# Moving the memory key/value projection of a decoder layer from the mixing block into the delta rule

## The chip, the cores and the metric

One Trainium2 chip, one core. The metric is the device time of one execution in microseconds (us), taken as the median of several runs. A profile shows one execution: TensorE (PE, with its weight loads as PEld), VectorE (DVE), ScalarE (ACT), GpSimd (POOL), and the DMA queues that SyncE (SP) and GpSimd issue on.

## The reference, cut to what matters

One decoder layer over a prompt of 1024 tokens and eight sample sequences of four tokens, model width 1024. Three mixers run on the normed input (a convolution, a gated delta rule, a sparse attention), are gated and summed; cross attention to a memory of 256 rows follows, and a squared-relu MLP. The part that is moved:

```python
mem_kv = jnp.stack([mem_prompt @ w_xk[l], mem_prompt @ w_xv[l]], axis=2).reshape(Bp, N_MEM, 2, X_HEADS, X_DH)
xp = xp + cross_attn(rmsnorm(xp, norm_x[l]), mem_kv[:, :, 0], mem_kv[:, :, 1], w_xq[l], w_xo[l])
```

`mem_prompt` is an input of 256 x 1024, the two weights are 1024 x 1024, and `mem_kv` is also an output. The product depends on inputs alone, so it may stand anywhere ahead of the cross attention. The delta rule goes through the prompt in chunks and carries a 128 x 128 state per head:

```python
v_new = vw_i - jnp.einsum('bhck,bhkv->bhcv', kcd_i, S)
S = S * jnp.exp(g_end)[..., None, None] + jnp.einsum('bhck,bhcv->bhkv', k_i * jnp.exp(g_end[..., None] - g_i)[..., None], v_new)
```

## The kernel before, in words

The layer runs in stages, each with its own block of instruction streams; a barrier and a clearing of semaphores stands between them: input projections (`mixer_inputs`), `delta_rule`, `sparse`, `mix_and_query`, `cross`, `output_and_mlp`. Within a stage each engine has its order written out by hand, and semaphores tie them.

**The mixing block** (`mix_and_query`) goes through a list of weight tiles: branch 0 to 7 (half of 1024 input rows each, 4 chunks of 128), 16 tiles "mem" (8 chunks), branch 8 to 23, 8 tiles "out", 8 tiles "query". Each product is done in three passes over values split in a rounded high part and a low rest (fp32r): high x high, low x high, high x low (L2657 to L2661). A branch tile is 4 chunks x 3 passes x 3 column pieces of 352; a mem tile is 8 chunks x 3 passes of 256 columns. `WeightRing` feeds the weights: SP loads a tile into one of two raw buffers, ScalarE rounds it (L143), GpSimd takes the rest (L147), TensorE multiplies; a round for tile i waits for the product of tile i - 2. SP's load of tile i waits for the rest of tile i - 2 (L136). Results go through two PSUM halves; the product of entry e waits until entry e - 2 has been copied out. In a branch tile VectorE multiplies the result by a gate (aux, 528 KB loaded by SP a tile ahead) and adds it to x (L2774, L2776). The split of the branch inputs (`high_of_branch`, `low_of_branch`) for branches 16 to 23 is done during mem tiles 2, 5, 8 and 11; it overwrites a buffer that branches 0 to 7 read. The memory itself is loaded at the start of the stage, after two low halves are done (L2602, L2603), and split into high and low during branch 4; mem results are copied by VectorE and stored by SP. Near the end of the stage the stored keys and values are read back from HBM for the cross attention.

**The delta rule** goes through 8 tiles of 128 tokens (t), with 4 heads side by side. A tile inverts a triangular matrix in levels 0 to 6: `level_y` and `level_xy` are groups of small TensorE matmuls (32x32 up to level 4, then 64x64), after each of which ScalarE (`keep_y`) or VectorE (`level_x`) turns the result into the next operand. Between the levels TensorE's order puts other work: preparations of tile t + 1 (`row_of`, `kk_of`, `kq_of`, `kt_of`, `vt_of`), the state chain of tile t - 1 (`decayed_keys`, `new_values`, `state_step`, `output`), and eight `compress` calls of 32 matmuls each over cached pages. The pages (4 of 128 KB per compress) come through a ring of six slots: SP loads two of each four, GpSimd the other two, each waiting for the compress of six steps before. SP's order in a tile is: queries/keys/values of tile t + 2 (768 KB), eight pairs of pages with an HBM-to-HBM spreading of bias rows after every second one (L785), in four tiles 512 KB of the prompt's keys and values (L819), and the gate of the next tile (256 KB, L779). After tile 7 comes the sample tail: the same steps for the 32 sample tokens (`sample_keys`, `sample_values`, `sample_output`, `sample_state`, `sample_turn`), on a state of 2 MB that SP loads near the start of the stage (L801). All 8 PSUM banks are named: PA, PB, L0, L1, CB, R0, R1, O; R0 holds the new values, R1 the decayed keys and the state's increment, and both are used once more for spreading the norms at the end.

The cross attention's scores (L2335) are plain fp32 products of 128x128 by 128x256, of which each appears as two matmul instructions in the trace.

Of the kernel before, what the change touches and what calls it, by code (L numbers as in the profile page):

```python
# [22 lines left out]
P = 128  # L23
# [649 lines left out]
def delta_rule(nc, t_dram, u, by_tile, by_token, ones, ident, norm_g, out, state_out, state_s_out, spread, pages, kct, vc, conv, spill, kv, kvp, early, space):  # L673
# [11 lines left out]
    with ExitStack() as ctx:  # L685
# [15 lines left out]
        cmp_w, page_ring, k_rows = S("cmp_w", [P, STEPS, 2, C]), S("page_ring", [P, RING, 4, 2 * PAGE]), S("k_rows", [P, P])  # L701
        state_s, xts, zs = S("state_s", [P, NB, H, P]), S("xts", [P, H, P]), S("zs", [P, H, NS])
# [10 lines left out]
        PA, PB, L0, L1, CB, R0, R1, O = range(8)  # L713
# [27 lines left out]
            "prompt_in", "early_zeroed", "early_made", "blocks_ready", "cmp_ready", "columns_ready", "tile_rows_mm", "rows_rounded", "rows_split", "picks_ready"))  # L741
        NL = LV + 2
# [4 lines left out]
        root_bank = lambda t: O if t < EARLY else (O, R0, R1)[t - EARLY]  # L747
# [22 lines left out]
        def _(sp):  # L770
# [30 lines left out]
            sp.dma_start(state_s[:, :, :, :], t_dram["state_gdn"]).then_inc(state_in, 16)  # L801
# [7 lines left out]
            for t in range(NT):  # L809
                if t + 2 < NT:  # L810
                    load(t + 2)
                for step in range(t * STEPS + RING, min((t + 1) * STEPS + RING, NB * STEPS)):
# [14 lines left out]
            for h in range(H):  # L827
                sp.wait_ge(updated, h + 1)
                sp.dma_start(state_s_out[:, :, h, :], state_s[:, :, h, :]).then_inc(sent, 16)
            sp.wait_ge(sent, 16 * (2 + H))  # L830
            sp.wait_ge(early_in, 16 * 7)
            sp.wait_ge(prompt_in, 16 * 4)

        @block.tensor
        def _(pe):
# [15 lines left out]
            def beta_of_row(t):  # L851
# [63 lines left out]
            def spread_root(t):  # L915
                pe.wait_ge(norm_ready, 1 if t < EARLY else 2)
                if t < EARLY:
                    pe.wait_ge(mean_ready, NT - 2 if t < 2 else NT - 1)
                    if t:
                        pe.wait_ge(normed, t)  # L920
                else:
                    pe.wait_ge(scaled, 1)
                for h in range(H):
# [45 lines left out]
            def decayed_keys(t):  # L969
# [3 lines left out]
                for h in range(H):  # L973
                    last = mm(full(R1)[:, h, :], kbg[:, t % 2, h, :], xt[:, h, :], start=True, stop=True)
                last.then_inc(kcd_mm, 1)

            def new_values(t):
                pe.wait_ge(vb_ready, t + 1)
                pe.wait_ge(kcd_ready, t + 1)
                for h in range(H):  # L980
                    mm(full(R0)[:, h, :], xt[:, h, :], vb[:, t % 2, h, :], start=True, stop=False)
                    last = mm(full(R0)[:, h, :], kcd[:, h, :], state[:, h, :], start=False, stop=True)
                last.then_inc(p1_mm, 1)

            def state_step(t):
                pe.wait_ge(vn_ready, t + 1)
                for h in range(H):
                    last = mm(full(R1)[:, h, :], kd[:, t % 2, h, :], vn[:, h, :], start=True, stop=True)
# [13 lines left out]
            def sample_keys():  # L1002
# [4 lines left out]
                for h in range(H):  # L1007
                    last = mm(full(R1)[:, h, :], kbg[:, t % 2, h, :], xts[:, h, :], start=True, stop=True)
                last.then_inc(kcd_mm, 1)

            def sample_values():
# [4 lines left out]
                for h in range(H):  # L1016
                    mm(full(R0)[:, h, :], xts[:, h, :], vb[:, t % 2, h, :], start=True, stop=False)
                    for m in range(2):
                        for q in range(B):
                            last = mm(full(R0)[blk(q), h, :], kcdm[:, m, h, blk(q)], state_s[:, m * B + q, h, :],  # L1020
# [55 lines left out]
            for t in range(NT):  # L1076
                behind = t >= 1
                level_y(t, 0)
# [16 lines left out]
                kk_of(t + 1)  # L1095
                level_y(t, 3)
                compress(t, 1)
                level_xy(t, 3)
                if t == NT - 1:
                    spread_root(1)  # L1100
                kq_of(t + 1)
                level_y(t, 4)
# [7 lines left out]
                compress(t, 4)  # L1110
                compress(t, 5)
                level_xy(t, 5)
                if behind:
                    output(t - 1)
                level_y(t, 6)
                vt_of(t + 1)
                compress(t, 6)
                compress(t, 7)
                level_xy(t, 6)
            level_y(NT, 0)  # L1120
# [15 lines left out]
            for h in range(2):  # L1136
                sample_state(h)
            sample_turn()
# [6 lines left out]
        def _(act):  # L1145
# [41 lines left out]
            def keep_keys(t):  # L1187
                act.wait_ge(kcd_mm, t + 1)
                if t < NT:
                    act.activation(kcd[:, :, :], full(R1), ACT.Copy, scale=-1.0).then_inc(kcd_ready, 1)  # L1190
                else:
                    act.wait_ge(zeroed, 4)
                    for m in range(2):
                        mine = slice(m * TS, (m + 1) * TS)
                        act.activation(padded(kcdm[:, m, :, :])[:, :, :, mine], padded(full(R1))[:, :, :, mine], ACT.Copy, scale=-1.0
                                       ).then_inc(kcdm_ready, 1)

            def keep_values(t):
                act.wait_ge(p1_mm, t + 1)
                act.activation(vn[:, :, :], full(R0), ACT.Copy).then_inc(vn_ready, 1)  # L1200
# [21 lines left out]

            for d in range(B):
# [10 lines left out]
            for t in range(NT):  # L1234
                behind = t >= 1
                row_decay(t + 1)
                keep_y(t, 1)
# [9 lines left out]
                keep_y(t, 4)  # L1247
                keep_y(t, 5)
# [7 lines left out]
            keep_past(NT - 1)  # L1256
            keep_y(NT, 1)
# [11 lines left out]
            roots(EARLY, NT + 1 - EARLY, NT + 1)  # L1269

# [61 lines left out]
        def _(dve):  # L1332
# [81 lines left out]
            def update(t):  # L1414
# [3 lines left out]
                for h in range(H):  # L1418
                    last = V.scalar_tensor_tensor(out=state[:, h, :], in0=state[:, h, :], scalar=end[:, t % 2, h:h + 1],
                                                  in1=full(R1)[:, h, :], op0=ALU.mult, op1=ALU.add)  # L1420
# [1818 lines left out]
```

## Time and profile before

| | us |
|---|---|
| median of three runs | 2771.37 |
| lowest, highest | 2763.08, 2772.17 |
| span of the profiled execution | 2765.6 |
| TensorE busy | 2623.4 (95%) |
| VectorE busy | 1292.0 (47%) |
| ScalarE busy | 859.8 (31%) |
| GpSimd busy | 701.6 (25%) |
| mean granted TensorE clock | 0.970 |

The span runs from the first to the last instruction of one execution; the profile has no other time of its own for it, and the runs of the metric are other executions. The chain of waits, followed back from the last instruction, covers the MLP at the end of the program only (30% of the span), so stages before it have to be read from their own stretches. Busy TensorE counts instructions that overlap in its pipeline; the granted clock has two levels, 1.0 (2.4 GHz) and 0.5 (1.2 GHz), and a mean between them is a mix of both.

### The profile page before, as it was taken

To read this page: it belongs to the slowest core of one execution; us is meant where nothing else is said; L and a number is where in the kernel's file an instruction comes from. 1 tells how busy PE (TensorE), PEld (TensorE's weight loads), DVE (VectorE), ACT (ScalarE), POOL (GpSimd) and SP (SyncE) were. 2 spreads that over 40 slices of the span, in tenths; PEclk is the share of its full clock that TensorE was granted. 3 is DMA by queue.
4 is the path that set the end of the run, shared out by engine and by line. 5 is a ranking of instruction groups with operands and counts; after the bars stand their busy time and mean duration, and the time that the engine had idled before them with its cause. 6 is when DMAs were issued, how large, how long until landed. Compare 5 with 4: busy or idle time off the path is not lost. (4 is left out here: it accounts for less than half of the span.)

```text
span 2765.6 us, 53441 instructions
## 1 busy us (share of the span) xinstructions
PE 2623.4 (95%) x22226; PEld 2432.9 (88%) x22226; DVE 1292.0 (47%) x2186; ACT 859.8 (31%) x1606; POOL 701.6 (25%) x554
## 2 busy tenths in 40 slices
PE   8999999999888896999979999999999999999997
PEld 7999999998867774666678999988999999999996
DVE  6999989413134346556543443243233324224233
ACT  5333111112223334777743132043221120220222
POOL 2222222223144331122115224101522222222222
PEclk9999999999968897999999999999999999999998
DMA  5122363332286636445235441152111111111112
GB/s 189 47 69 55 101 108 93 94 93 78 71 281 217 217 126 222 138 150 166 93 144 180 134 162 47 61 198 92 46 46 47 46 46 46 45 42 45 46 46 71
DMA packets 149348, 290.38 MB, mean 105 GB/s; under 512 B 28356, under 2 KB 97160, under 8 KB 146354
## 3 DMA queue, kind: packets, MB, share of 16 engines
q1 hardware_dynamic: 137586, 255.49, 29.2%
q0 software_dynamic: 11520, 31.47, 3.6%
q8 instruction: 176, 2.88, 0.4%
q14 instruction: 66, 0.54, 0.1%
HBM read 245.94 MB, written 51.93 MB: 108 GB/s over the span
## 5 line engine op out<-in xcount | busy, mean ns | idle before, releaser
L147 POOL TENSOR_TENSOR mlp_w_low<-mlp_w_raw,mlp_w_high 128x1024 fp32r<-128x1024 f32 x72 | 173.6, 2411 | 649.4 <-ACT mlp_w_high L143 649.4
L373 PE MATMUL in_psum<-x_high,in_w_high 128*128 128x352 f32 x1416 | 266.1, 330 | 21.4 <-DVE x_low L568 11.4
L147 POOL TENSOR_TENSOR in_w_low<-in_w_raw,in_w_high 128x1024 fp32r<-128x1024 f32 x59 | 147.3, 2497 | 545.4 <-ACT in_w_high L143 545.4
L143 ACT ACTIVATE mlp_w_high<-mlp_w_raw 128x1024 fp32r<-128x1024 f32 x72 | 76.4, 1061 | 621.5 <-PE mlp_psum L2893 621.5
L2893 PE MATMUL mlp_psum<-mlp_in,mlp_w_high 128*128 128x352 f32 x1536 | 264.9, 324 | 0.0
L373 PEld LDWEIGHTS in_psum<-x_high,in_w_high 128*128 128x128 f32 x1416 | 236.9, 191 | 29.6 <-issue 15.1
L373 PE MATMUL in_psum<-x_low,in_w_high 128*128 128x352 f32 x1416 | 259.5, 325 | 0.0
L373 PE MATMUL in_psum<-x_high,in_w_low 128*128 128x352 f32 x1416 | 259.0, 324 | 0.0
L2893 PEld LDWEIGHTS mlp_psum<-mlp_in,mlp_w_high 128*128 128x128 f32 x1536 | 251.2, 189 | 0.2
L373 PEld LDWEIGHTS in_psum<-x_low,in_w_high 128*128 128x128 f32 x1416 | 235.5, 190 | 0.0
L373 PEld LDWEIGHTS in_psum<-x_high,in_w_low 128*128 128x128 f32 x1416 | 234.7, 189 | 0.0
L2661 PE MATMUL mix_psum<-branch_halves,mix_w_high 128*128 128x352 f32 x960 | 178.6, 326 | 11.8 <-DVE branch_halves L2746 8.6
L527 DVE SCALAR_TENSOR_TENSOR branches<-glu_prompt,conv_a_taps,branches 128x1024 f32<-128x1024 f32 x120 | 187.9, 1566 | 0.0
L147 POOL TENSOR_TENSOR mix_w_low<-mix_w_raw,mix_w_high 128x1024 fp32r<-128x1024 f32 (+1 forms) x56 | 110.4, 1972 | 304.5 <-ACT mix_w_high L143 304.5
L2893 PE MATMUL mlp_psum<-hidden_high,mlp_w_high 128*128 128x352 f32 x960 | 177.9, 324 | 1.8 <-PEq L86 1.8
L2893 PE MATMUL mlp_psum<-hidden_high,mlp_w_low 128*128 128x352 f32 x960 | 177.8, 324 | 0.0
L2893 PE MATMUL mlp_psum<-hidden_low,mlp_w_high 128*128 128x352 f32 x960 | 177.8, 324 | 0.0
L143 ACT ACTIVATE in_w_high<-in_w_raw 128x1024 fp32r<-128x1024 f32 x59 | 62.4, 1057 | 363.8 <-PE in_psum L373 348.4
L2661 PEld LDWEIGHTS mix_psum<-branch_halves,mix_w_high 128*128 128x128 f32 x960 | 160.5, 191 | 12.4 <-issue 12.2
L2893 PEld LDWEIGHTS mlp_psum<-hidden_high,mlp_w_high 128*128 128x128 f32 x960 | 159.0, 189 | 2.0 <-issue 2.0
L2893 PEld LDWEIGHTS mlp_psum<-hidden_high,mlp_w_low 128*128 128x128 f32 x960 | 159.2, 189 | 0.0
L2893 PEld LDWEIGHTS mlp_psum<-hidden_low,mlp_w_high 128*128 128x128 f32 x960 | 159.0, 189 | 0.0
(496 smaller groups left out, 4430.0 us busy)
## 6 DMA issues: line engine op xcount, KB each, us to landing
mlp_w_raw<-in_w_mlp SPq DMA_DIRECT2D x64, 512.0 KB, 3.5
in_w_raw<-in_w_in SPq DMA_DIRECT2D x59, 512.0 KB, 4.2
gdnp_page_ring<-in_cache_cmp POOLq DMA_DIRECT2D x128, 128.0 KB, 5.0
gdnp_page_ring<-in_cache_cmp SPq DMA_DIRECT2D x128, 128.0 KB, 5.5
u_scratch<-stage SPq DMA_DIRECT2D x28, 528.0 KB, 5.2
aux<-u_scratch SPq DMA_DIRECT2D x24, 528.0 KB, 4.0
nsa_ring<-in_cache_slc SPq DMA_DIRECT2D x90, 128.0 KB, 4.0
nsa_ring<-in_cache_slc POOLq DMA_DIRECT2D x70, 128.0 KB, 3.6
```

The costliest lines, as they stand in the source:

```text
L143: act.activation(self.high[:, i % 2, 0:k * P], self.raw[:, i % 2, 0:k * P], ACT.Copy).then_inc(self.rounded, 1)
L147: self.nc.gpsimd.tensor_tensor(self.low[:, i % 2, 0:k * P], self.raw[:, i % 2, 0:k * P], self.high[:, i % 2, 0:k * P].bitcast(F32), ALU.su ...
L373: return mm(psum[:, e % 2, n, 0:WN], w[:, i % 2, c * P:(c + 1) * P], a[:, c, n * WN:(n + 1) * WN], start=x == 0 and c == 0, stop=x == 2 an ...
L527: V.scalar_tensor_tensor(out=y, in0=src, scalar=w, in1=y, op0=ALU.mult, op1=ALU.add).then_inc(conv_chain, 1)
L2661: return mm(psum[:, e % 2, n, 0:cols.stop - cols.start], w[:, i % 2, c * P:(c + 1) * P], a(c)[:, cols], start=x == 0 and c == 0, stop=x == ...
L2893: return mm(psum[:, e % 2, n, 0:WN], w[:, i % 2, c * P:(c + 1) * P], a(c)[:, column(n)], start=x == 0 and c == 0, stop=x == 2 and c == CHU ...
```

## The change

The 16 mem tiles leave `mix_and_query`, with the load, the split and the store of the memory. `delta_rule` gets them: `mem_in` (the memory, 1 MB), two buffers `mem_w` of one weight tile each, two buffers `mem_out`. Each tile is done as 8 plain fp32 products of 256 columns into half of one PSUM bank (M). Tiles 1 to 7 take two each, as 16 units spread between the levels (`more`), the last two stand in the sample tail between `sample_state` 1 and `sample_turn` (`project(range(rest, ...))`). ScalarE copies the results (`keep_mem`), SP loads weights and stores results between its page loads. To free a bank, R0 and R1 become one, R; to free memory, the sample state takes the place of the page ring and is loaded after the last compress. In the mixing block the split for branches 16 to 23 moves into branches 8 to 11.

```diff
+            def load_mem(m):
+                if 0 <= m < MEM_TILES:
+                    if m >= 2:
+                        sp.wait_ge(mem_mm, m - 1)
+                    sp.dma_start(mem_w[:, m % 2, :], t_dram["w_mem"][m]).then_inc(mem_w_in[m % 2], 16)
+            def store_mem(m):
+                if 0 <= m < MEM_TILES:
+                    sp.wait_ge(mem_kept, m + 1)
+                    sp.dma_start(mem_dram[m], mem_out[:, m % 2, :]).then_inc(mem_stored[m % 2], 16)
...
+                if t == 0:
+                    sp.dma_start(mem_in[:, :, :], t_dram["mem"].rearrange("c p n -> p c n")).then_inc(mem_landed, 16)
+                for step in range(t * STEPS + RING, (t + 1) * STEPS + RING):
+                    k = step - t * STEPS - RING
+                    if k == 2:
+                        store_mem(2 * (t - MEM_FIRST) - 1)
+                        load_mem(2 * (t + 1 - MEM_FIRST) - 1)
+                    if k == 5:
+                        store_mem(2 * (t - MEM_FIRST))
+                        load_mem(2 * (t + 1 - MEM_FIRST))
+                    if step >= NB * STEPS:
+                        continue
                     load_pages(sp, step, (0, 1), pages_in)
...
+            sp.wait_ge(cmp_mm, NB * STEPS)
+            sp.dma_start(state_s[:, :, :, :], t_dram["state_gdn"]).then_inc(state_in, 16)
+            load_mem(MEM_TILES - 1)
+            store_mem(2 * (NT - MEM_FIRST) - 1)
...
+            def project(units):
+                for unit in units:
+                    m, c = divmod(unit, CHUNKS)
+                    if unit == 0:
+                        pe.wait_ge(mem_landed, 16)
+                    if c == 0:
+                        pe.wait_ge(mem_w_in[m % 2], 16 * (m // 2 + 1))
+                        if m:
+                            pe.wait_ge(mem_kept, m)
+                    last = mm(mem_bank(m), mem_w[:, m % 2, c * P:(c + 1) * P], mem_in[:, c, :], start=c == 0, stop=c == CHUNKS - 1)
+                    if c == CHUNKS - 1:
+                        last.then_inc(mem_mm, 1)
...
                     decayed_keys(t - 1)
                 if t == NT - 1:
                     spread_root(0)
+                more(0, 2)
                 level_xy(t, 1)
                 beta_of_row(t + 1)
                 compress(t, 0)
+                more(2)
...
                 compress(t, 2)
+                more(6, 2)
                 level_xy(t, 4)
                 kt_of(t + 1)
                 compress(t, 3)
+                more(8)
                 level_y(t, 5)
...
+            def keep_mem(m):
+                if 0 <= m < MEM_TILES:
+                    act.wait_ge(mem_mm, m + 1)
+                    if m >= 2:
+                        act.wait_ge(mem_stored[m % 2], 16 * (m // 2))
+                    act.activation(mem_out[:, m % 2, :], mem_bank(m), ACT.Copy).then_inc(mem_kept, 1)
...
-    order += [("mem", m, t["w_mem"][m], CHUNKS) for m in range(16)]
...
-            sp.wait_ge(branch_split, 2)
-            sp.dma_start(mem, t["mem"].rearrange("c p n -> p c n")).then_inc(mem_in, 16)
...
-                if kind == "mem" and c in (2, 5, 8, 11):
-                    high_of_branch(8 + (c - 2) // 3)
+                if kind == "branch" and 8 <= c < 12:
+                    high_of_branch(c)
```

The other units stand in the same way: 3 behind `kk_of`, 4 behind compress 1, 5 behind `kq_of`, 9 and 10 behind compress 4 and 5, 11 behind `output`, 12 and 13 behind compress 6 and 7, 14 and 15 at the end of the tile.

## Rows read from the trace of the kernel before

**Rows 1.** The page's busy times: engine, us, share of span, instructions.

```profile
PE 2623.4 (95%) x22226; PEld 2432.9 (88%) x22226; DVE 1292.0 (47%) x2186; ACT 859.8 (31%) x1606; POOL 701.6 (25%) x554
```

**Rows 2.** Windows, mixing block: us, busy by engine, PEclk, DMA share, GB/s.

```profile
1470.32:1527.49 57.17, 50.11 (x386) 46.95 (x385) 17.25 (x20) 20.42 (x20) 38.09 (x16) 1.00 0.61 186
1527.49:1562.43 34.94, 34.94 (x219) 34.94 (x218) 14.60 (x11) 3.79 (x6) 7.90 (x7) 1.00 0.45 136
```

**Rows 3.** Windows, delta rule: tiles 1 to 7, then tile 7.

```profile
809.05:1013.45 204.40, 186.81 (x4804) 155.41 (x4804) 87.65 (x270) 70.94 (x220) 74.83 (x116) 0.87 0.64 207
985.90:1013.45 27.55, 26.22 (x714) 22.80 (x714) 12.93 (x43) 11.83 (x34) 9.04 (x13) 1.00 0.49 160
```

**Rows 4.** Groups by line, mem products: count, busy us, mean ns, idle before.

```profile
L2661 PE MATMUL mix_psum<-spare_tiles,mix_w_high 128*128 128x256 f32 x256 | 34.0, 285 | 5.5 <-DVE branches L2785 2.1 <-ACT mix_w_high L143 2.0 <-DVE x L2767 1.5
```

**Rows 5.** Groups by line, VectorE in branch tiles, 1527 to 1600 us.

```profile
L2776 DVE TENSOR_TENSOR x<-x,x_square_sum 128x1056 f32<-128x1056 f32 x12 | 16.8, 1400 | 0.4
L2774 DVE TENSOR_TENSOR x_square_sum<-mix_psum,aux 128x1056 f32<-128x1056 f32 x12 | 15.1, 1258 | 37.8 <-DMA aux<-u_scratch 29.7 <-PE mix_psum L2661 8.1
```

**Rows 6.** Groups by line, VectorE's low halves, 1430 to 1545 us.

```profile
L2746 DVE TENSOR_TENSOR branch_halves<-branches,branch_halves 128x1056 fp32r<-128x1056 f32 x8 | 15.8, 1977 | 23.3 <-ACT branch_halves L2705 23.3
```

**Rows 7.** Timeline of SP and ScalarE, start of mixing: start, us, instruction.

```profile
1419.45 0.38 SPq L2603 DMA_DIRECT2D branches<-in_mem  x1
...
1433.02 0.63 ACT L143 ACTIVATE mix_w_high<-mix_w_raw 128x512 fp32r<-128x512 f32 x1 [13.90 <-DMA mix_w_raw<-in_w_branch]
```

**Rows 8.** Timeline of TensorE, third branch tile; in brackets idle before.

```profile
1433.79 2.43 PE L2661 MATMUL mix_psum<-branch_halves,mix_w_high 128*128 128x352 f32 x8 [3.21 <-ACT mix_w_high L143]
```

**Rows 9.** Windows, start of mixing.

```profile
1428.00:1432.00 4.00, 2.58 (x17) 2.29 (x15) 0.00 (x0) 0.00 (x0) 0.00 (x0) 1.00 0.99 338
```

**Rows 10.** Groups by line, the cross attention's fp32 scores.

```profile
L2335 PE MATMUL x_psum<-mem_keys,x_queries 128*128 128x256 f32 x128 | 33.8, 387 | 0.0
```

**Rows 11.** Timeline, cross attention.

```profile
1842.10 1.03 PE L2335 MATMUL x_psum<-mem_keys,x_queries 128*128 128x256 f32 x4
1842.30 0.38 ACT L2437 ACTIVATE hidden_high<-x_psum 128x256 fp32r<-128x256 f32 x1
...
1842.97 0.38 PE L2344 MATMUL x_psum<-ident,x_probs 128*128 128x128 f32 x2
```

**Rows 12.** Waits of TensorE, 806 to 1013.4 us: us, times, longest.

```profile
PE gdnp_psum L901 <- DMA gdnp_page_ring<-in_cache_cmp: 7.2, 5, 4.3
```

**Rows 13.** Windows of 5 us, start of the third tile.

```profile
860.00:865.00 5.00, 4.77 (x81) 4.11 (x82) 3.78 (x14) 2.04 (x6) 2.80 (x6) 1.00 0.64 195
870.00:875.00 5.00, 5.00 (x121) 3.79 (x120) 1.61 (x6) 1.61 (x4) 0.76 (x2) 0.50 0.71 250
```

**Rows 14.** Timeline of TensorE and SP in the third tile.

```profile
880.00 0.64 PE L901 MATMUL gdnp_psum<-gdnp_page_ring,gdnp_cmp_w 128*32 128x128 f32 x16
885.85 0.65 PE L901 MATMUL gdnp_psum<-gdnp_page_ring,gdnp_cmp_w 128*32 128x128 f32 x16
...
887.49 2.38 SPq L766 DMA_DIRECT2D gdnp_page_ring<-in_cache_cmp  x4
```

**Rows 15.** DMA issues: queue, count, KB each, median us to landing.

```profile
mix_w_raw<-in_w_mem SPq DMA_DIRECT2D x16, 512.0 KB, 3.8
...
gdnp_page_ring<-in_cache_cmp SPq DMA_DIRECT2D x128, 128.0 KB, 5.5
gdnp_z<-gate_by_tile SPq DMA_DIRECT2D x8, 256.0 KB, 14.0
kv_prompt<-out_kv SPq DMA_DIRECT2D x4, 512.0 KB, 9.5
```

**Rows 16.** Timeline of TensorE, sample tail.

```profile
1030.54 0.64 PE L1020 MATMUL gdnp_psum<-gdnp_state_s,gdnp_kcdm 128*32 128x128 f32 x16
...
1045.94 1.12 PE L1054 MATMUL gdnp_psum<-ident,gdnp_o 128*128 128x128 f32 x4 [5.95 <-DVE gdnp_o L1524]
1048.19 2.09 PE L1046 MATMUL gdnp_psum<-gdnp_vexp,gdnp_kd 32*128 32x256 f32 x16 [1.14 <-DVE gdnp_state_s L1531]
```

More of the change, by code:

```diff
@@ L670, in _, with delta_rule @@
                     pass
-def delta_rule(nc, t_dram, u, by_tile, by_token, ones, ident, norm_g, out, state_out, state_s_out, spread, pages, kct, vc, conv, spill, kv, kvp, early, space):
+def delta_rule(nc, t_dram, u, by_tile, by_token, ones, ident, norm_g, out, state_out, state_s_out, spread, pages, kct, vc, conv, spill, kv, kvp, early, space, mem_dram):
     H, C, LV = GH, 32, 5
@@ L829, in _ @@
                 sp.dma_start(state_s_out[:, :, h, :], state_s[:, :, h, :]).then_inc(sent, 16)
+            for m in range(2 * (NT - MEM_FIRST), MEM_TILES):
+                store_mem(m)
             sp.wait_ge(sent, 16 * (2 + H))
@@ L832, in _ @@
             sp.wait_ge(prompt_in, 16 * 4)
+            for s in range(2):
+                sp.wait_ge(mem_stored[s], 16 * (MEM_TILES // 2))
         @block.tensor
@@ L973, in decayed_keys @@
                 for h in range(H):
-                    last = mm(full(R1)[:, h, :], kbg[:, t % 2, h, :], xt[:, h, :], start=True, stop=True)
+                    last = mm(full(R)[:, h, :], kbg[:, t % 2, h, :], xt[:, h, :], start=True, stop=True)
                 last.then_inc(kcd_mm, 1)
@@ L980, in new_values @@
                 for h in range(H):
-                    mm(full(R0)[:, h, :], xt[:, h, :], vb[:, t % 2, h, :], start=True, stop=False)
-                    last = mm(full(R0)[:, h, :], kcd[:, h, :], state[:, h, :], start=False, stop=True)
+                    mm(full(R)[:, h, :], xt[:, h, :], vb[:, t % 2, h, :], start=True, stop=False)
+                    last = mm(full(R)[:, h, :], kcd[:, h, :], state[:, h, :], start=False, stop=True)
                 last.then_inc(p1_mm, 1)
@@ L987, in state_step @@
                 for h in range(H):
-                    last = mm(full(R1)[:, h, :], kd[:, t % 2, h, :], vn[:, h, :], start=True, stop=True)
+                    last = mm(full(R)[:, h, :], kd[:, t % 2, h, :], vn[:, h, :], start=True, stop=True)
                 last.then_inc(ds_mm, 1)
@@ L1007, in sample_keys @@
                 for h in range(H):
-                    last = mm(full(R1)[:, h, :], kbg[:, t % 2, h, :], xts[:, h, :], start=True, stop=True)
+                    last = mm(full(R)[:, h, :], kbg[:, t % 2, h, :], xts[:, h, :], start=True, stop=True)
                 last.then_inc(kcd_mm, 1)
@@ L1077, in _ @@
                 behind = t >= 1
+                at = 2 * CHUNKS * (t - MEM_FIRST)
+                more = (lambda k, n=1: project(range(at + k, at + k + n))) if t >= MEM_FIRST else (lambda k, n=1: None)
                 level_y(t, 0)
@@ L1095, in _ @@
                 kk_of(t + 1)
+                more(3)
                 level_y(t, 3)
                 compress(t, 1)
+                more(4)
                 level_xy(t, 3)
@@ L1101, in _ @@
                 kq_of(t + 1)
+                more(5)
                 level_y(t, 4)
@@ L1114, in _ @@
                     output(t - 1)
+                more(11)
                 level_y(t, 6)
@@ L1117, in _ @@
                 compress(t, 6)
+                more(12)
                 compress(t, 7)
+                more(13)
                 level_xy(t, 6)
+                more(14, 2)
+            rest = 2 * CHUNKS * (NT - MEM_FIRST)
             level_y(NT, 0)
@@ L1137, in _ @@
                 sample_state(h)
+            project(range(rest, MEM_TILES * CHUNKS))
             sample_turn()
@@ L1269, in _ @@
             roots(EARLY, NT + 1 - EARLY, NT + 1)
+            for m in range(2 * (NT - MEM_FIRST), MEM_TILES):
+                keep_mem(m)
         @block.gpsimd
@@ L2575, in mix_and_query @@
         x_in = [sem(f"x_in{s}") for s in range(4)]
-        mem_stored = [sem(f"mem_stored{s}") for s in range(4)]
         keys_in = sem("keys_in")
@@ L2659, in product @@
                 w, a = ((ring.high, high), (ring.high, low), (ring.low, high))[x]
[L2660 to L2661 removed]
+                cols = slice(n * WN, (n + 1) * WN)
+                return mm(psum[:, e % 2, n, 0:WN], w[:, i % 2, c * P:(c + 1) * P], a(c)[:, cols],
                           start=x == 0 and c == 0, stop=x == 2 and c == k - 1)
@@ L2687, in _ @@
                     pe.wait_ge(branch_split, 4 * (c // 8 + 1))
-                if kind == "mem" and c == 0:
-                    pe.wait_ge(mem_split, 1)
-                for n in range(1 if kind == "mem" else SPLIT):
+                for n in range(SPLIT):
                     for x in range(3):
```

73 lines of the change are left out of this document (29 added, 44 removed).

## The prediction

> **What bounds the kernel now.** I read the busy shares first. TensorE is busy for 95% of the span [rows 1]: a stage that is full of matmuls ends when its matmuls end, and taking products out of it gives back their wall time. Then I took the two stages that the change touches, by windows. The removed products stand in one stretch of the mixing block, from 1470.32 to 1527.49 us; TensorE is busy for 50.11 of its 57.17 us, and in the six branch tiles behind it for all of 34.94 us [rows 2]. In the delta rule the seven tiles that get new products run from 809.05 to 1013.45 us: TensorE is busy for 186.81 of 204.40 us, so only 17.6 us are idle, at a mean granted clock of 0.87 [rows 3]. The reader is to see that the work is moved from one stage that TensorE bounds into another that it nearly bounds, not into an empty one.
>
> **The change part by part.** *Removed from the mixing block.* 16 tiles of 24 products of 256 columns; the 256 instructions with the high half of the weights alone are 34.0 us busy [rows 4]. The branch tile after the stretch starts at 1527.49 and needs nothing from it, so all of **57.2 us** [rows 2] goes, waits included, if branch 8 follows branch 7 without a stall. What the stretch covered: four high and low halves for the next branch. They now lie in branches 8 to 11, five tiles ahead of their use. There VectorE has 1.26 + 1.40 us of a gating tile [rows 5] and 1.98 us of a low half [rows 6], 4.6 us, against 5.8 us of a branch tile (34.94 / 6). It also waits 29.7 us in 12 tiles for gate values [rows 5], 2.5 us each, but TensorE needs the bank only a tile later. I cost this at nothing; without the cover it is about 1.3 us (2.5 + 4.6 - 5.8) in each of four tiles.
>
> At the start of the block the load of the memory (1 MB) and SP's wait ahead of it go. In the trace that load is issued at 1419.45, just ahead of the third weight tile, which ScalarE gets at 1433.02 [rows 7], with TensorE idle for 3.21 us behind that [rows 8]. The DMA engines are full until 1432, at 338 GB/s in the last 4 us [rows 9], so 1 MB less brings the tile 3.1 us earlier at that rate, less at a higher one: I take **2.5 us**, between 0 and 3.2. Together 59.7 us.
>
> *Added to the delta rule.* 16 tiles of 8 plain fp32 products of 256 columns, 128 in all, 112 of them in tiles 1 to 7. The nearest row is the score product of the cross attention, the same shape and type: 128 instructions for 64 products, 33.8 us busy [rows 10], 0.528 us a product; and two products (four instructions) started at 1842.10 with the next matmul at 1842.97 [rows 11], 0.435 us a product in a stream. Most of the new ones stand alone between groups of small matmuls, so I take the middle, 0.48 us: 112 x 0.48 = 53.8 us (48.7 to 59.1). Against this stand the 17.6 us of idle time. The longest of its waits are for pages, 7.2 us [rows 12]. The products stand ahead of most of these waits, and more time in a tile lets pages arrive: I take 12 us as filled (0 to 17.6). So **+42 us**.
>
> *Clock.* The clock falls around the start of many tiles, after small matmuls with short gaps: 1.00 ahead of the third tile's first products, 0.50 ten microseconds later [rows 13]. A mean of 0.87 over 204.4 us is 53 us at the lower level (1.2 GHz). Up to four products of a tile may fall there, at twice the price: 0.435 x 4 in five tiles is 9 us more at worst. But denser work may end such stretches earlier, worth at most half of 53 us. I take **0** (-27 to +9).
>
> *Weights.* Two loads of 512 KB and two stores of 128 KB a tile are added to SP's queue. The second weight tile of a tile is issued just ahead of SP's third page pair and needed after the fourth compress. In the tile shown, the third and fourth pairs are issued from 887.49 on, while the second compress ended at 880.64 and the fourth at 886.50 [rows 14]: SP trails. A load of 512 KB took 3.8 us in the mixing block, and one of the same size in the delta rule 9.5 us [rows 15]. If SP keeps that lag, 887.5 + 9.5 = 897.0 is 6.7 us after TensorE gets there (886.5 and eight products of 0.48, 890.3). If SP follows the second compress at once, the load has 5.9 us until the end of the fourth and 1.9 us of four products, 7.8 us, and TensorE waits 0 to 2 us. The slower tile (29 us become 35 to 36) gives SP time to catch up, so I take under 1 us a tile, **+6 us** (0 to 47, 7 x 6.7). Behind a waiting product stand all matmuls of the tile.
>
> *What is hidden.* The copies out of PSUM are 16 of 0.38 us (ScalarE, 128x256 [rows 11]), and ScalarE is busy for 70.94 of 204.40 us [rows 3]; one that delayed its neighbours by its whole length would cost 14 x 0.38 = 5 us. One PSUM bank in place of two adds no wait: each writer already waits for the reader of the use before. The 2 MB of state is now loaded after the last compress, about 1013.45; its reader ran at 1030.54 [rows 16], and at the 207 GB/s of the tiles [rows 3] 2 MB take 10 us, so it is hidden by 7 us.
>
> *Tail.* 16 products, 7.0 us in a stream, stand where TensorE is idle for 5.95 us for VectorE's scaling; the 1 us that sticks out falls on the 1.14 us that TensorE waits for VectorE right behind [rows 16]. **0** (-1 to +3), the two last stores included.
>
> **Sum.** -59.7 + 42 + 0 + 6 + 0 = -11.7 us. The profiled execution has a span of 2765.6 us; what lies around it is not in the profile, and the median of the three runs is 5.8 us above that span. I apply the difference to the median: 2771.4 - 11.7 = 2759.7, say **2760 us**.
>
> **Rivals.** *The weights come late* (ends slower). Place: TensorE's wait for the weight tile at the ninth unit of tiles 1 to 7; price 6.7 us each as worked out above, 47 us. It eats the gain from 2.5 us a tile on (17.7 / 7). Time: -59.7 + 42 + 47 = +29, 2801 us. For it: a gate load of only 256 KB lands after 14.0 us [rows 15], and SP is behind the compress in the tile shown; SP's spreading of the bias rows precedes both. Against: pages of the same queue land in 5.5 us in the median [rows 15], and SP's lag shrinks when a tile takes 7 us longer. The Trainium skill, page "DMA: Bandwidth & Descriptors", section "Why a DMA increments its semaphore by 16 and not by 1", says that a copy runs on as many engines, at most 16, as divide its slowest dimension on both sides; the bias spread has 2 there, so by that rule two engines carry it and hold up their share of every later load of SP. By that rule this rival comes out; the trace agrees in the long landings and does not show single engines.
>
> *Nothing is filled.* The products cost 0.528 us and the idle time stays, as waits of a chain that runs through VectorE and ScalarE: -59.7 + 59.1 = -0.6, 2771 us. For it: the first waits of a tile, ahead of any product, are of this kind. Against: the largest, for pages, are not.
>
> *The clock stays up.* The dense products shorten the stretches at 1.2 GHz by three quarters: 0.75 x 27 = 20 us, -11.7 - 20 = -32, 2740 us. For it: in tile 7 the clock was 1.00 throughout and the tile took 27.55 us [rows 3], against 204.40 / 7 = 29.2 us for the mean. Against: the clock falls around the start of a tile, where no product was put. The page "TensorE: Matmul & The Clock Gate" of the Trainium skill, section "Loop structure matters more than you think", says that matmuls kept back to back keep the clock up; by that rule this rival comes out, while the stretch from 870 us on, busy throughout and still at 0.50 [rows 13], does not agree for small matmuls.
>
> *The mixing block does not give it back*: VectorE or the gate loads hold up branches 8 to 15 by 14 us: +2, 2774 us. The 34.94 us without an idle time under the same loads [rows 2] speak against it.
>
> **How the numbers follow.** Forecast 0.45 (own range 2750 to 2768), late weights 0.18, nothing filled 0.20, clock 0.15, no return 0.02. About 0.3%, 8.3 us, is what a measurement tells from no change. Faster by more: 0.37 of the forecast, all of the clock case and 0.02 of the third, 0.54. Slower: 0.16 of late weights and 0.04 of the others, 0.20; within it: 0.26. The range reaches into the clock case and part of the late weights: 2738 to 2786.
>
> **What would show it.** Mixing block: branch 8 right behind branch 7, the third weight tile earlier. Delta rule: 204.4 us become about 252, products at 0.44 to 0.53 us, page waits under 7 us, waits for the memory weights under 1 us a tile. Wrong if TensorE waits for weights for over 18 us, if the mean clock in tiles 1 to 7 rises above 0.93 or falls below 0.82, or if the mixing block loses less than 55 us.

## The result and the profile after

The changed kernel is slower: 2786.4 us in the median of four runs, the kernel before 2771.8 us, a ratio of 1.0062 with a 95% interval of 1.0045 to 1.0078. The forecast was 2760 us, 12 us faster. The medians are 14.7 us apart, the two profiled executions 20.5 us, and by their stages that comes out so (starts of the stages from the timelines, lengths from the windows):

| stretch | before, us | after, us | difference, us |
|---|---|---|---|
| up to the first tile of the delta rule | 778.34 | 779.29 | +0.95 |
| tile 0 | 30.71 | 31.57 | +0.86 |
| tiles 1 to 7 | 204.40 | 277.06 | +72.66 |
| sample tail, to the first matmul of the next stage | 45.01 | 48.47 | +3.46 |
| from there to the first matmul of the mixing block | 358.86 | 360.89 | +2.03 |
| mixing block to the end | 1348.28 | 1288.82 | -59.46 |

The mixing block gave back what it should. What went wrong is in tiles 1 to 7. The page's busy times of the changed kernel answer to [rows 1]: TensorE's share of the span is 95% again, and this average shows nothing of it.

```profile
PE 2642.5 (95%) x22098; PEld 2421.5 (87%) x22098; DVE 1278.2 (46%) x2169; ACT 846.0 (30%) x1605; POOL 661.7 (24%) x538
```

The windows over tiles 1 to 7, and over the third of these tiles around a wait (us, busy time by engine, granted clock of TensorE, DMA share, GB/s), changed kernel:

```profile
810.86:1087.92 277.06, 247.45 (x5027) 183.34 (x5027) 87.71 (x273) 74.31 (x233) 74.93 (x116) 0.90 0.59 187
...
909.00:915.00 6.00, 5.99 (x151) 4.44 (x149) 1.18 (x3) 0.77 (x3) 2.50 (x3) 1.00 0.83 216
915.00:919.00 4.00, 0.01 (x1) 0.02 (x1) 0.00 (x0) 0.00 (x0) 1.07 (x2) 1.00 0.74 250
919.00:922.00 3.00, 3.00 (x36) 1.80 (x36) 0.00 (x0) 1.94 (x7) 0.13 (x1) 0.63 0.15 51
922.00:925.00 3.00, 3.00 (x49) 1.96 (x49) 0.67 (x4) 0.34 (x2) 1.88 (x4) 0.80 0.80 214
925.00:928.00 3.00, 3.00 (x30) 2.43 (x33) 2.94 (x9) 0.81 (x3) 0.14 (x1) 1.00 0.92 296
```

Against [rows 3] TensorE is busy for 60.6 us more and idle for 29.6 us in place of 17.6. What it waits for in these tiles is one thing (waits of TensorE: us in total, times, longest); the page waits of [rows 12] are gone:

```profile
PE gdnp_psum L910 <- DMA gdnp_mem_w<-in_w_mem: 28.3, 7, 4.8
PE gdnp_psum L993 <- issue: 0.6, 1, 0.6
```

Seven waits, one in each tile, always at the ninth product, the first that reads the second weight tile. The third tile shows how one comes about. TensorE's timeline (start, us, instruction; in brackets the idle time before it): the second compress, the same product at full and at half clock, and the wait.

```profile
906.38 0.64 PE L953 MATMUL gdnp_psum<-gdnp_page_ring,gdnp_cmp_w 128*32 128x128 f32 x16
906.95 0.70 PE L910 MATMUL gdnp_psum<-gdnp_mem_in,gdnp_mem_w 128*128 128x256 f32 x2
...
918.99 0.70 PE L910 MATMUL gdnp_psum<-gdnp_mem_in,gdnp_mem_w 128*128 128x256 f32 x2 [3.99 <-DMA gdnp_mem_w<-in_w_mem]
...
921.11 1.22 PE L910 MATMUL gdnp_psum<-gdnp_mem_in,gdnp_mem_w 128*128 128x256 f32 x2
```

SP's queue in the same tile, and the answer for this one load, with its landing:

```profile
908.11 0.65 SPq L793 DMA_DIRECT2D toeplitz<-bias_rows  x1
908.81 0.39 SPq L819 DMA_DIRECT2D out_mem<-gdnp_mem_out  x1
909.24 0.66 SPq L814 DMA_DIRECT2D gdnp_mem_w<-in_w_mem  x1
```

```profile
L814 SPq DMA_DIRECT2D gdnp_mem_w<-in_w_mem x1: 658/658/658, 909.2 to 909.2; - x1
DMA to landing us min/median/max: 9.7/9.7/9.7
```

SP is no longer behind: the second compress ends at 907.0, and 1.1 us later SP issues a piece of the bias spread, then the store of a finished tile, then the load, at 909.24. TensorE wants the tile at 915.0 (918.99 - 3.99), 8.0 us after that compress. The load starts 2.2 us late and takes 9.7 us: 2.2 + 9.7 - 8.0 = 3.9 us of wait. The seven loads of this place take 9.2 to 11.2 us, the other loads of tiles 1 to 7, which are issued a page pair further behind a spread, 5.6 to 7.4 us. And the wait is not the whole price: after four idle microseconds the granted clock is 0.63 and then 0.80 over the next six, that is, at 1.2 GHz for part of them, and a product takes 1.22 us. In all, the clock stands at 1.2 GHz for about 55 us of these tiles (a mean of 0.90 over 277.06 us).

In the mixing block, TensorE's waits from its first matmul to the end of its products, and the third weight tile's arrival at ScalarE, which answers to [rows 7]:

```profile
PE mix_psum L2726 <- DVE branch_halves L2803: 8.4, 1, 8.4
```

```profile
1509.70 0.63 ACT L143 ACTIVATE mix_w_high<-mix_w_raw 128x512 fp32r<-128x512 f32 x1 [10.62 <-DMA mix_w_raw<-in_w_branch]
```

The start of the block is the only wait left; the 3.21 us of [rows 8] are gone.

### The profile page after: what moved, and what is told of

The parts are those of the page before. It is cut to its first block and busy times, and to the rows that moved or that the text cites. A ratio compares the mean times of both kernels' runs of the same rounds, so it can differ in the third digit from the quotient of the medians.

```text
span 2786.1 us, 53134 instructions
## 1 busy us (share of the span) xinstructions
PE 2642.5 (95%) x22098; PEld 2421.5 (87%) x22098; DVE 1278.2 (46%) x2169; ACT 846.0 (30%) x1605; POOL 661.7 (24%) x538
## 5 line engine op out<-in xcount | busy, mean ns | idle before, releaser
L3050 DVE TENSOR_TENSOR mlp_buf<-mlp_psum,mlp_square_sum 128x1056 f32<-128x1056 f32 x32 | 40.2, 1258 | 223.5 <-PE mlp_psum L2943 223.5
```

What stands on the lines that cost most here:

```text
L3050: V.tensor_tensor(thirds(buf[:, c % 2, :]), out, thirds(total[:, :]), ALU.mult).then_inc(evacuated, 1)
```

## The experiments

Theory A: the second weight tile is late because it is issued late. Rival B: the products and the traffic themselves are dear. Rival C: the bias spread ahead of the load in SP's queue holds it up. Rival D came up on the way: the products pay for part of themselves through the clock. All times are medians; the kernel before stood between 2766.7 and 2769.2 us in these comparisons.

**Second load earlier.**

```diff
+                    if k == 0:
+                        load_mem(2 * (t + 1 - MEM_FIRST) - 1)
                     if k == 2:
                         store_mem(2 * (t - MEM_FIRST) - 1)
-                        load_mem(2 * (t + 1 - MEM_FIRST) - 1)
```

> The load of the second weight tile of tiles 1 to 7 is issued with the first page pair of the tile instead of ahead of the third: about 12 us earlier, nothing else changes. Theory A (the changed kernel is slower because this tile lands 4.0 us after TensorE wants it, 28.3 us of waits in seven tiles, the rest of the forecast holds): the waits fall under 3 us in all, tiles 1 to 7 take 240 to 252 us instead of 277, the time is 2751 to 2762 us, faster than the kernel before. Rival B (the products and their traffic cost what they cost; TensorE then waits for something else, pages or VectorE, in the same places): tiles 1 to 7 stay above 265 us, the time above 2775 us.

Measured: 2748.6 us, ratio 0.9924 (0.9911 to 0.9937): faster than the kernel before. Tiles 1 to 7 and the last tile alone (windows), and the waits for weights:

```profile
812.68:1055.07 242.39, 234.04 (x5028) 176.76 (x5028) 87.60 (x273) 73.86 (x233) 75.11 (x116) 0.96 0.65 214
1019.95:1055.07 35.12, 34.80 (x747) 27.34 (x746) 14.01 (x44) 11.16 (x34) 5.88 (x7) 1.00 0.45 143
```

```profile
PE gdnp_psum L911 <- DMA gdnp_mem_w<-in_w_mem: 2.5, 1, 2.5
```

The waits had cost the whole gain; B falls. The time is also below A's range, which began at 2751 us. The run is 38 us below the changed kernel though the waits were only 28.3: TensorE's busy time fell too, from 247.45 to 234.04 us, with the clock up from 0.90 to 0.96. The last tile also gives the price of a product, since it has a clock of 1.00 here and in [rows 3]: (34.80 - 26.22) / 16 = 0.536 us.

**No more loads.**

```diff
-                if 0 <= m < MEM_TILES:
-                    if m >= 2:
-                        sp.wait_ge(mem_mm, m - 1)
+                if 0 <= m < 2:
```

> Only the first two weight tiles are loaded and all 16 products tiles use them: 14 loads of 512 KB and every wait for weights are left out (so 14 of the 16 key/value tiles are those of other weights); products, copies and stores stay. Theory A: no wait for weights, 2748 to 2760 us, within 5 us of the run with the early load, since what counted was when the tile lands and not its traffic. Rival B (7 MB more in the tiles slow pages and gates): at least 10 us below the run with the early load.

Measured: 2746.1 us, 0.9914 (0.9900 to 0.9929), 2.5 us below the run before it. Seven megabytes of loads less are worth next to nothing: it is not the traffic. (Two waits of together 5.6 us stay in the first tile, where the two loads that are left land.)

**The load ahead of the spread.**

```diff
                     load_pages(sp, step, (0, 1), pages_in)
+                    if k == 1:
+                        load_mem(2 * (t + 1 - MEM_FIRST) - 1)
                     if step % 2:
                         spread_bias(step // 2 - RING // 2)
```

> The load of the second weight tile moves by one place in SP's order, ahead of the spread of a piece of the bias rows and of the store of a finished tile, still behind the second page pair: it is issued about 1.1 us earlier. Theory A (the tile is late because it is issued late, the queue's other copies matter little): the landing takes about 8 us as before, the waits shrink by 1.1 us a tile to 18 to 22 us in all, time 2776 to 2782 us. Rival C (the bias spread, carried by few engines, and the store hold up the load behind them): the landing falls to 4 to 6 us, the waits fall under 8 us, time 2758 to 2768 us.

Measured: 2755.7 us, 0.9942 (0.9926 to 0.9959). The waits for weights, and the third tile's second load:

```profile
PE gdnp_psum L913 <- DMA gdnp_mem_w<-in_w_mem: 5.9, 5, 2.4
```

```profile
L814 SPq DMA_DIRECT2D gdnp_mem_w<-in_w_mem x1: 1187/1187/1187, 897.2 to 897.2; - x1
DMA to landing us min/median/max: 5.3/5.3/5.3
```

A single place in the queue, about a microsecond, and the seven loads land in 4.0 to 6.8 us. Theory A in its plain form falls here, C holds: the load was not only issued late, it was slow. The waits that are left, of at most 2.4 us, still go with a mean clock of 0.92 in tiles 1 to 7 (TensorE busy for 242.92 of 249.57 us), so this run gains less than the one with the spread cut the other way.

**Store and load change places**, to tell the spread from the store, which also stood ahead.

```diff
                     if k == 2:
-                        store_mem(2 * (t - MEM_FIRST) - 1)
                         load_mem(2 * (t + 1 - MEM_FIRST) - 1)
+                        store_mem(2 * (t - MEM_FIRST) - 1)
```

> Only the load of the second weight tile and the store of a finished tile change places: the load is issued 0.43 us earlier, behind the bias spread as before, ahead of the store. If the spread holds it up: it lands in 8.5 to 9.7 us, the waits stay at 22 to 28 us, time 2776 to 2787 us. If the store holds it up: it lands in 5 to 7 us, the waits fall under 10 us, time under 2768 us.

Measured: 2782.1 us, 1.0048 (1.0030 to 1.0065); the seven loads land in 9.2 to 12.2 us. It is not the store.

```profile
PE gdnp_psum L910 <- DMA gdnp_mem_w<-in_w_mem: 26.5, 8, 5.6
```

**The spread cut the other way**, every load where the change put it.

```diff
-                i, part, off, m, to = k // 8, k // 2 % 4, *((0, TP, 0), (LB_FULL, 640, TP))[k % 2]
+                r, off, m, to = 8 * (k // 2), *((0, TP, 0), (LB_FULL, 640, TP))[k % 2]
...
-  [[LB_FULL + LB_WIN, 2], [-1, C], [1, m]])
-  sp.dma_start(toeplitz[2 * i:2 * i + 2, blk(part), to:to + m], src)
+  [[LB_FULL + LB_WIN, 8], [-1, 8], [1, m]])
+  sp.dma_start(toeplitz[:, r:r + 8, to:to + m], src)
```

> The changed kernel with its loads where they are; only the pieces of the bias spread are cut the other way: 8 heads by 8 rows instead of 2 heads by 32 rows each, the same bytes in the same rows of 2.5 and 4 KB, so that the slowest dimension is 8 and not 2. Rival C in its narrow form (the spread's few engines hold up their share of the load behind it): the second weight tile lands in 5 to 7 us instead of 9.7, its waits fall from 28.3 us to under 9, time 2752 to 2768 us. Other theories (the store ahead of the load, or the order alone): landing still above 9 us, time above 2778 us.

Measured: 2745.4 us, 0.9916 (0.9901 to 0.9930): 41 us below the changed kernel, by the shape of a copy that nothing waits for until the end of the stage. Tiles 1 to 7, the waits for weights, and the third tile's second load:

```profile
809.48:1047.91 238.43, 230.15 (x5027) 173.54 (x5027) 87.38 (x273) 74.24 (x233) 75.70 (x117) 0.98 0.68 219
```

```profile
PE gdnp_psum L910 <- DMA gdnp_mem_w<-in_w_mem: 4.3, 6, 1.2
```

```profile
L814 SPq DMA_DIRECT2D gdnp_mem_w<-in_w_mem x1: 1087/1087/1087, 896.6 to 896.6; - x1
DMA to landing us min/median/max: 5.2/5.2/5.2
```

The seven loads land in 5.2 to 6.2 us. This is what the rule quoted in the prediction asks for (the Trainium skill, page "DMA: Bandwidth & Descriptors", section "Why a DMA increments its semaphore by 16 and not by 1"): eight in place of two on the slowest dimension. The run agrees with it in its effect, and the trace goes further than the rows shown here, as it keeps the time of every update of a semaphore. Each of these loads raises its semaphore 16 times, as its parts land. In the changed kernel, 14 parts of each of the seven loads are there 4.7 to 6.4 us after the issue, and the last two only after 8.8 to 11.2 us. With the new cut all 16 are there within 6.2 us. A piece of the spread updates its own semaphore 3 times with the old cut (96 updates for 32 pieces in the kernel before) and 9 times with the new one (288), in both cases one more than its slowest dimension. So two of the sixteen parts of the load were held up; the places that the spread writes would be no reason for just two. Two is also the number that the rule gives for the old cut.

**The new cut in the kernel before**, the same edit.

> The kernel before, with the bias spread cut into 8 heads by 8 rows as in the run that did this to the changed kernel. It tells how much of that run's gain belongs to the moved projection. If the spread hurts only through the memory weights: 2765 to 2773 us, no change. If its two engines also held up pages and gates before: the waits for pages (7.2 us) go and the clock rises a little, 2752 to 2764 us, pages of SP land in under 4.5 us instead of 6.3.

Measured: 2764.1 us, 0.9977 (0.9965 to 0.9989), 5 us faster; the waits for pages are gone. Tiles 1 to 7, and SP's pages in them, which took 6.3 us to land before:

```profile
809.47:1009.67 200.20, 184.99 (x4803) 154.98 (x4804) 85.79 (x270) 71.20 (x220) 74.94 (x116) 0.89 0.67 213
```

```profile
gdnp_page_ring<-in_cache_cmp SPq DMA_DIRECT2D x105, 128.0 KB, 3.9
```

The spread cost the kernel before 5 us and the changed one 41, because only the change put a load with a short deadline behind it. With the cut in both kernels the moved projection makes the kernel 2764.1 - 2745.4 = 19 us faster.

**One product of eight**, for the price of the products.

```diff
-                    last = mm(mem_bank(m), mem_w[:, m % 2, c * P:(c + 1) * P], mem_in[:, c, :], start=c == 0, stop=c == CHUNKS - 1)
                     if c == CHUNKS - 1:
-                        last.then_inc(mem_mm, 1)
+                        mm(mem_bank(m), mem_w[:, m % 2, c * P:(c + 1) * P], mem_in[:, c, :], start=True, stop=True).then_inc(mem_mm, 1)
```

> The early load, and of each weight tile's eight products only the last one is computed (7/8 of the sum of each key and value is left out); loads, copies and stores stay. This gives the price of 112 products, 98 in tiles 1 to 7 and 14 in the tail. Theory A (idle time between the small matmuls is filled): 0.33 to 0.40 us net a product in the tiles, so 32 to 39 us less than with all products, 2712 to 2728 us. Rival (nothing is filled, each product adds its whole 0.53 to 0.6 us): 52 to 62 us less, 2690 to 2706 us. If the mixing block gave back clearly less than 60 us, the time stays above 2735 us.

Measured: 2740.8 us, 0.9893 (0.9876 to 0.9910), outside the ranges of A and of its rival, and above 2735 us, which was to show a mixing block that gives back less; the profile shows another reason, and the run says nothing of the price. A new wait took the products' place: with shorter tiles SP falls behind again, and now the first weight tile is late, at the start of a tile (waits, and one of them on the timeline).

```profile
PE gdnp_psum L1012 <- DMA gdnp_mem_w<-in_w_mem: 38.5, 6, 7.9
```

```profile
882.78 0.36 PE L1012 MATMUL gdnp_psum<-gdnp_y,gdnp_xx 32*32 32x32 f32 x8 [7.87 <-DMA gdnp_mem_w<-in_w_mem]
```

**One product of eight, no more loads**, both edits together, to take that wait away (one of 5.2 us stays, in the first tile).

> The price of the products without any late weights: only the first two weight tiles are loaded, and of each tile's eight products only the last is computed (so 14 key/value tiles are those of other weights, and 7/8 of every sum is left out); copies and stores stay. Against the run that loads two tiles and computes all products (2746.1 us) 98 products leave tiles 1 to 7 and 14 the tail. Theory A (a product is worth 0.54 us at full clock, the idle time of the tiles takes some of it, the net is the forecast's 0.375 us): 2704 to 2714 us. Nothing filled: 53 us and the tail's 3 less, 2688 to 2694 us. Rival D (the products pay for themselves, since with them TensorE has no gaps and its clock stays at 1.00, and without them it falls back to the 0.87 of the kernel before): over 2717 us, tiles 1 to 7 above 210 us at a clock below 0.90.

Measured: 2722.7 us, 0.9828 (0.9814 to 0.9843), 23 us below the run with all products and no loads, although the sample tail is 3 us longer without them (49.95 us against 46.93). Tiles 1 to 7 here, then in the run with all products and no loads:

```profile
807.65:1022.27 214.62, 192.72 (x4831) 159.56 (x4831) 85.53 (x271) 75.52 (x233) 75.77 (x118) 0.88 0.66 211
...
807.33:1048.48 241.15, 231.55 (x5028) 174.78 (x5028) 87.37 (x273) 73.86 (x233) 75.74 (x118) 0.97 0.61 189
```

What D foretold came: without the products the clock is 0.88, with them 0.97. But the clock is only half of it. The 98 products of these tiles are 98 x 0.536 = 52.5 us and lengthened them by 26.5 us, 0.27 us each. Of the 26 us that came back, 12.3 are idle time filled (21.9 us against 9.6), as A has it, and 13.7 are busy time, 38.8 us more in place of 52.5, as the clock rose.

**Both loads earlier, and a new order in the tail.** The first load goes from the sixth to the fourth page pair, the second to the first; eight of the tail's products go in pairs into four gaps.

```diff
+                    if k == 0:
+                        load_mem(2 * (t + 1 - MEM_FIRST) - 1)
+                    if k == 3:
+                        load_mem(2 * (t + 1 - MEM_FIRST))
...
             new_values(NT - 1)
+            project(range(rest, rest + 2))
             spread_root(3)
```

> Both weight tiles are loaded earlier (the second with the first page pair, the first with the fourth), and in the tail the eight products of the last tile but one stand in four gaps of TensorE, two in each, with the two last stores issued ahead of the sample states' stores. Theory A: no wait for weights, every tile at a clock of 0.95 or more, tiles 1 to 7 in 228 to 238 us, the tail 2 to 4 us shorter, 2732 to 2744 us. Rival: the early load's run is already at what the pages allow, 2745 to 2752 us.

Measured: 2742.8 us, 0.9914 (0.9901 to 0.9928), at the upper end of A. With the old spread, loads issued earlier land later, and 4.6 us of waits for weights stay:

```profile
gdnp_mem_w<-in_w_mem SPq DMA_DIRECT2D x14, 512.0 KB, 11.9
```

The tail came out longer and not shorter, 47.97 us against 46.29 in the run with the early load: it ends with VectorE, and the gaps that were filled at its start open again at its end.

```profile
1081.78 0.66 PE L1110 MATMUL gdnp_psum<-ident,gdnp_o 128*128 128x128 f32 x4 [2.30 <-DVE gdnp_o L1613]
1084.04 2.09 PE L1102 MATMUL gdnp_psum<-gdnp_vexp,gdnp_kd 32*128 32x256 f32 x16 [1.60 <-DVE gdnp_state_s L1620]
```

**New cut and earlier loads** (the second load at `k == 1`, the first at `k == 3`).

> The changed kernel with the new cut of the spread, and besides the loads of both weight tiles issued one and two page steps earlier. Theory A with C: the last 4.3 us of waits for weights go, tiles 1 to 7 take 228 to 236 us at a clock of 0.98 or more, 2734 to 2743 us. Rival: the waits that are left stand for nothing (another engine is late behind them), 2744 to 2748 us as with the new cut alone.

Measured: 2739.5 us, 0.9897 (0.9882 to 0.9912): no wait for weights, tiles 1 to 7 in 235.34 us at 0.98, as A has it.

**New cut, products in groups of four.**

```diff
-                more(0, 2)
+                more(0, 4)
...
-                more(6, 2)
+                more(4, 4)
...
-                more(10)
+                more(8, 4)
...
-                more(14, 2)
+                more(12, 4)
```

> The changed kernel with the new cut of the spread, and the 16 products of a tile in four groups of four in place of twelve groups of one or two. Against 2745.4 us with the groups as they were. If a product that stands alone pays for itself (0.54 us against about 0.46 in a stream): 0.07 us x 9 x 7 = 4 us less, 2739 to 2743 us. Rival D (single products are the filling that keeps TensorE busy while VectorE and ScalarE work; without them the gaps and the low clock return): 2752 to 2775 us, idle time in tiles 1 to 7 above 15 us and a clock below 0.94.

Measured: 2736.5 us, 0.9890 (0.9874 to 0.9905). Tiles 1 to 7, then the last of them alone:

```profile
810.09:1037.20 227.11, 219.48 (x5027) 181.19 (x5027) 87.79 (x275) 74.92 (x233) 74.98 (x116) 0.98 0.71 228
...
1003.24:1037.20 33.96, 33.32 (x746) 28.41 (x745) 13.48 (x43) 11.31 (x34) 6.36 (x8) 1.00 0.51 154
```

TensorE is busy for 10.7 us less than with the groups of one and two (230.15), 0.095 us a product: 0.44 us in place of 0.536. The gaps did not come back (7.6 us idle, clock 0.98), so the products need not be scattered to act as filling.

**All three together.**

> The new cut of the spread, both loads of weights earlier and four groups of four products together. If the gains add up (the loads gave 6 us on top of the cut, the groups 9): 2729 to 2734 us. If they are the same microseconds (with the groups the second weight tile is wanted later anyway, and 1.7 us of waits for weights are left): 2734 to 2739 us, no different from the groups of four without the earlier loads.

Measured: 2734.8 us, 0.9878 (0.9861 to 0.9895). It can't be told from the groups of four alone, so the two gains are largely the same microseconds. This version is 1.2% faster than the kernel before and 1.9% faster than the changed one.

## Why the prediction was wrong

In the order of its sum, with what the two profiled executions show:

| step | forecast, us | measured, us |
|---|---|---|
| mixing block | -59.7 | -59.5 |
| 112 products in tiles 1 to 7 | +53.8 | +60.0 |
| idle time filled | -12 | -16.3 |
| clock | 0 | +0.6 |
| waits for weights | +6 | +28.3 |
| tail | 0 | +3.5 |
| other stretches | 0 | +3.8 |

The products are 112 x 0.536 us; idle time filled is 17.6 us less the 1.3 that the changed tiles idle for anything but weights; the clock's term is what is left of 60.6 us more busy time. The sum is +20.4.

**The step that failed is the weights.** "I take under 1 us a tile" was measured as 4.0. Its first half came true: SP caught up with TensorE as soon as the tiles were longer, and the time from the second compress to the ninth product was 8.0 us where 7.8 was worked out. The second half did not. Its "0 to 2 us" fits a landing of up to 9.5 us, that of a 512 KB load in this stage [rows 15], counted from the second compress on: 9.5 - 7.8 = 1.7. The load is not issued there. SP first issues two pages, a piece of the spread and a store, 2.2 us that the sum put at nothing; and the seven landings were 9.2 to 11.2 us, not in the main below 9.5 us as "under 1 us" needs. So 3.9 us came out where at most 2 were worked out, and what such a wait does to the clock was priced at nothing as well. The point "from 2.5 us a tile on" was there, and it was passed.

The sign was there beforehand. The prediction says that the trace does not show single engines, but in the kernel before, 14 of the 16 parts of each of the seven gate loads of tiles 1 to 7, which stand right behind a spread, landed by 8.1 us, and the last two at 10.7 to 15.2 us. With the new cut in the kernel before, all 16 came within 7.3 us. The landings of 9.5 and 14.0 us in [rows 15] were thus what a load behind the spread takes, and the 5.5 us of the pages set against the rival were not its measure.

The rival "the weights come late" had the place right, to the ninth product of all seven tiles, and the mechanism of the spread right. Its lag of SP was wrong, and so its wait of 6.7 us; and neither it nor the forecast priced what a wait does to the clock. The changed tiles take 38.6 us more than with the new cut (277.06 against 238.43): 21.3 us of it is idle time (29.6 against 8.3), 17.3 us is busy time, the same instructions at a lower clock (0.90 against 0.98; by these means about 55 us at 1.2 GHz against 10).

**The clock** looks right at 0 and is not. With the weights in time it gives back 16.7 us: 186.81 + 60.0 = 246.8 us of busy time would be due, and 230.15 were measured. That is the mechanism of the rival "the clock stays up", worked out as 20 us; the late weights took it away again in the changed kernel. The page "TensorE: Matmul & The Clock Gate" of the Trainium skill, section "Loop structure matters more than you think", has matmuls kept back to back hold the clock up; the 0.98 with the new cut beside 0.90 in the changed kernel agrees.

**Products.** A product between groups of small matmuls costs 0.536 us, above the 0.48 taken and just beyond the upper bound, the score products' 0.528 [rows 10]. The idle time took more than forecast, so that the two errors cancel to within 2 us, which is luck. **Mixing block** and **page waits** came as worked out. The **tail** is 0.5 us beyond its bound; 1.8 us of it is the wait of TensorE's sequencer at the end of the stage, 6.32 us against 4.56, behind the two last stores. The 3.8 us of the other stretches are not explained. They are small beside what those stretches differ by anyway: tile 0 took 28.3 to 33.6 us over the runs above, and the kernel before with the new cut has 360.1 us from the delta rule to the mixing block.

What stays open: the trace does not name the engine of a late part, so that they are the same two each time is not shown. Nor is it shown when a short wait brings the clock down: with the load ahead of the spread, waits of 1.1 to 2.4 us were followed by 1.2 GHz, while the waits of up to 1.1 us that the new cut leaves in tiles 2 to 7 were not.

## What to carry to other kernels

When work is moved beside a stream of transfers, work out its loads as a deadline: when the issuing queue gets there, past everything it must issue first, plus the longest landing of that size in that stage, against the moment the consumer is ready. Look at the copies that stand ahead of such a load, also at those that nobody waits for: the shape of one decided between 0.6% slower and 0.8% faster. Price a wait on TensorE above its own length where the clock is seen to fall behind it, and put products of one kind in groups of a few rather than singly.

## What the runs showed of the hardware

A copy with 2 on its slowest dimension made the 512 KB load behind it in the same queue land in 9.2 to 11.2 us, through two of its 16 parts; with the same bytes cut to 8 by 8 it was 5.2 to 6.2 us. An idle time of 4 us on TensorE was followed by some six at a mean granted clock between 0.63 and 0.80, and seven of them, 28.3 us, went with 17.3 us more of busy time. The same fp32 product took 0.536 us in groups of one and two between small matmuls and 0.44 us in groups of four, at a granted clock of 1.00 in the last tile both times: (33.32 - 26.22) / 16 with the groups of four. And products added to tiles in which TensorE was busy for 192.72 of 214.62 us cost 0.27 us for each 0.536 us of work, as idle time was filled and the clock rose from 0.88 to 0.97.
